# Turning feed-forward tiles, queries and keys on VectorE instead of TensorE, and high-part products first

**Trace summary.** How to read it: one execution, slowest core, us unless ns; L and a number is a source line. 1 busy time by engine, 2 the same in 40 slices (tenths; PEclk the granted TensorE clock), 3 DMA queues, 4 the chain that set the end, 5 groups by cost and what they waited for, 6 DMA issues and landing times.

```text
span 2704.8 us, 36227 instructions
## 1 busy us (share of the span) xinstructions
PE 2687.3 (99%) x12463; PEld 2235.4 (83%) x12463; DVE 1511.8 (56%) x1771; ACT 1363.9 (50%) x1833; POOL 205.6 (8%) x289
## 2 busy tenths in 40 slices
PE   9999999999999999999999999999999999999998
PEld 7888888888888888888888888888888889888887
DVE  6444455666555555554445564445777755546754
ACT  6544456654444444444444654446565445555543
POOL 2100011100000000000000001001110000121200
PEclk9999999999999999999999999999999999999999
DMA  8876666666655555556666766666676666685564
GB/s 303 303 232 217 215 230 208 202 233 213 223 198 191 189 190 186 192 188 204 208 205 199 245 221 221 212 204 230 226 229 226 237 215 217 217 274 199 178 215 163
DMA packets 161745, 585.46 MB, mean 216 GB/s; under 512 B 19200, under 2 KB 19248, under 8 KB 160880
## 3 DMA queue, kind: packets, MB, share of 16 engines
q1 hardware_dynamic: 133632, 485.03, 53.3%
q0 software_dynamic: 27296, 97.99, 10.9%
q10 hardware_dynamic: 720, 1.11, 0.1%
HBM read 542.06 MB, written 43.56 MB: 217 GB/s over the span
## 4 chain that ended last, share of the span: by engine, by line
PE 94%; ACT 2%; DVE 2%; issue 1%; DMA 1%; POOL 0%; SPq 0%; POOLq 0%; ACTq 0%; DVEq 0%
PE acc L718 29%; PE acc L720 29%; PE acc L719 29%; PE turn L751 1%; DVE cv L2113 1%; ACT w_hi L1226 1%; PE turn L1017 1%; ACT dec L1507 1%; DVE w_lo L1728 0%; PE ps_s L1169 0%; PE ps_s L1170 0%; PE ps_y L812 0%; ACT cv L1527 0%; PE ps_y L922 0%; DMA raw<-stream 0%
## 5 line engine op out<-in xcount | busy, mean ns | idle before, releaser
L1728 DVE TENSOR_TENSOR w_lo<-raw,w_hi 128x1024 fp32r<-128x1024 f32 x919 | 1120.7, 1224 | 943.6 <-ACT w_hi L1226 936.3
L1226 ACT ACTIVATE w_hi<-raw 128x1024 fp32r<-128x1024 f32 x919 | 966.5, 1059 | 908.0 <-PE acc L720 861.6
L718 PE MATMUL acc<-w_hi,x_t_hi 128*128 128x512 f32 (+1 forms) x2400 | 952.5, 397 | 0.4
L720 PE MATMUL acc<-w_hi,x_t_lo 128*128 128x512 f32 (+1 forms) x2400 | 933.7, 389 | 0.0
L719 PE MATMUL acc<-w_lo,x_t_hi 128*128 128x512 f32 (+1 forms) x2400 | 932.2, 388 | 0.0
L720 PEld LDWEIGHTS acc<-w_hi,x_t_lo 128*128 128x128 f32 x2400 | 450.4, 188 | 93.3
L718 PEld LDWEIGHTS acc<-w_hi,x_t_hi 128*128 128x128 f32 x2400 | 450.8, 188 | 91.0 <-DVE w_lo L1728 2.3
L719 PEld LDWEIGHTS acc<-w_lo,x_t_hi 128*128 128x128 f32 x2400 | 451.1, 188 | 89.8 <-issue 1.9
L718 PE MATMUL acc<-w_hi,ff_t_hi 128*128 128x512 f32 x352 | 137.3, 390 | 0.0
L720 PE MATMUL acc<-w_hi,ff_t_lo 128*128 128x512 f32 x352 | 137.0, 389 | 0.0
L719 PE MATMUL acc<-w_lo,ff_t_hi 128*128 128x512 f32 x352 | 136.9, 389 | 0.0
(11 more groups left out here) (391 smaller groups left out, 2650.9 us busy)
## 6 DMA issues: line engine op xcount, KB each, us to landing
raw<-stream SPq DMA_DIRECT2D x919, 512.0 KB, 4.2
d_in<-tile POOLq DMA_DIRECT2D x20, 512.0 KB, 3.7
d_ev<-tile POOLq DMA_DIRECT2D x20, 512.0 KB, 4.2
d_x<-tile POOLq DMA_DIRECT2D x16, 512.0 KB, 4.1
xin<-d_x POOLq DMA_DIRECT2D x16, 512.0 KB, 7.1
qkv<-d_in POOLq DMA_DIRECT2D x32, 192.0 KB, 3.5
xin<-x POOLq DMA_DIRECT2D x8, 512.0 KB, 8.4
gates<-d_in POOLq DMA_DIRECT2D x8, 512.0 KB, 5.7
```

Source lines behind the costliest of these rows:

```text
L718: nc.tensor.matmul(out, a_hi, w_hi[:, s, w], start=first and c == 0, stop=False)
L720: mm = nc.tensor.matmul(out, a_lo, w_hi[:, s, w], start=False, stop=last and c == UCH - 1)
L1226: nc.scalar.activation(w_hi[:, u.slot, :], raw[:, u.slot, :], ACT.Copy).then_inc(hi_ready, 1)
L1728: nc.vector.tensor_tensor(w_lo[:, s, :], raw[:, s, :], w_hi[:, s, :].bitcast(F32), ALU.subtract).then_inc(lo_ready, 1)
```

**Timings so far.**

- median of three runs: 2706.95 us (2706.7 to 2707.67)
- the profiled execution, and its span: 2706.35 us, 2704.8 us
- PE busy: 2687.3 us (99%)
- DVE busy: 1511.8 us (56%)
- ACT busy: 1363.9 us (50%)
- POOL busy: 205.6 us (8%)
- granted TensorE clock: 0.999
- DMA: 585.46 MB, mean 216 GB/s

**Reference program.**

```python
# first block
q_sb, k_sb, v_sb, q_ca, k_ca, v_ca, gate_sb, gate_ca = split(rmsnorm(x, g_mix) @ w_in)   # 8 + 8 heads of 128
y_sb = stick_breaking_attention(q_sb, k_sb, v_sb)
y_ca = chunked_relpos_attention(q_ca, k_ca, v_ca, rel_bias)
x = x + (sigmoid(gate_sb) * (y_sb @ w_sb_out) + sigmoid(gate_ca) * (y_ca @ w_ca_out)) @ w_mix_out
g_ff, u_ff = split(rmsnorm(x, g_ffn) @ w_ffn_in)                 # 2 x 5632 columns
x = x + (silu(g_ff) * u_ff) @ w_ffn_out
...
# odd layer of the second block: 16 latent heads, 128 plain and 64 rotated dimensions
q = (rms_norm(c_q, mla_q_norm_w) @ mla_w_uq).reshape(b_, l_, 16, 192)
kv = (rms_norm(c_kv, mla_kv_norm_w) @ mla_w_ukv).reshape(b_, l_, 16, 256)
q_nope, q_rope = q[..., :128], rope(q[..., 128:], positions)
k_nope, v = kv[..., :128], kv[..., 128:]
y_c = causal_block_attention(concat(q_nope, q_rope), concat(k_nope, k_rope), v) * silu(z_c)
```

**Change tried.** Three things. (1) The weights of the projections have their columns put in another order on the host, so that a 32-wide block of two heads' (or of query's and key's, or four chunks') columns lies together in DRAM. GpSimd's queue then loads them with the token's index inside a block of 32 on the partitions, and VectorE's transpose, which turns blocks of 32 x 32 in place, finishes the turn. That is done for the 11 feed-forward tiles, which now go to DRAM and back, for queries and keys of the 16 heads of the first attention, and for the plain part of queries and keys of the 16 latent heads, in pairs. Everything else is turned on TensorE as before. (2) Values are loaded apart from queries and keys. (3) In a unit, TensorE does the eight products with `w_hi` first, and waits for `w_lo` only ahead of the last four.

```diff
         def unit(u, src, chunk, bank, first, last, width=NBW):
-            pe.wait_ge(lo_ready, u.times(1, 1 + RING))
             s = u.slot
+            pe.wait_ge(hi_ready, u.times(1, 1))
             for c in range(UCH):
                 w = slice(c * width, (c + 1) * width)
                 for t in range(TH):
-                    a_hi = src[0][:, chunk + c, t * P:(t + 1) * P]
-                    a_lo = src[1][:, chunk + c, t * P:(t + 1) * P]
                     out = acc[2 * bank + t][:, 0:width]
-                    nc.tensor.matmul(out, a_hi, w_hi[:, s, w], start=first and c == 0, stop=False)
-                    nc.tensor.matmul(out, a_hi, w_lo[:, s, w], start=False, stop=False)
-                    mm = nc.tensor.matmul(out, a_lo, w_hi[:, s, w], start=False,
-                                          stop=last and c == UCH - 1)
+                    for x in range(2):
+                        nc.tensor.matmul(out, src[x][:, chunk + c, t * P:(t + 1) * P], w_hi[:, s, w],
+                                         start=first and c == 0 and x == 0, stop=False)
+            pe.wait_ge(lo_ready, u.times(1, 1 + RING))
+            for c in range(UCH):
+                w = slice(c * width, (c + 1) * width)
+                for t in range(TH):
+                    mm = nc.tensor.matmul(acc[2 * bank + t][:, 0:width], src[0][:, chunk + c, t * P:(t + 1) * P],
+                                          w_lo[:, s, w], start=False, stop=last and c == UCH - 1)
             mm.then_inc(unit_used, 1)
...
 # GpSimd's queue, first attention
-            for t in range(TH):
-                src = heads[j % 2][:, t, :, bass.ds(m, 1), :].rearrange("p m h d -> p m (h d)")
-                pool.dma_start(qkv[j][:, t, :, :], src).then_inc(at_loaded[j], 16)
+            for b in range(HD // SQ):
+                src = d_in[:, bass.ds(m.times(2 * HD, 3072 * (j % 2) + 2 * SQ * b), 2 * SQ)]
+                pool.dma_start(qk_b[j][b * SQ:(b + 1) * SQ, :, :], src.rearrange("(a j) n -> j a n", j=SQ))\
+                    .then_inc(at_loaded[j], 16)
+            src = d_in[:, bass.ds(m.times(HD, 3072 * (j % 2) + 2048), HD)]
+            pool.dma_start(v_h[j][:, :, :], halves(src)).then_inc(at_loaded[j], 16)
...
 # GpSimd's queue, feed-forward
+        for n in range(11):
+            pool.wait_ge(sums_out, B0["ffn"] + 2 * n + 1 + 3)
+            pool.dma_start(halves(d_h), tile[0][:, :, :]).then_inc(cols_in, 16)
+            pool.wait_ge(cols_in, H_MOVES * n + 64 + 16)
+            pool.wait_ge(turned, 2 * (TURN["ffo"] + n))
+            for b in range(P // SQ):
+                pool.dma_start(h_b[b * SQ:(b + 1) * SQ, :, :],
+                               d_h[:, b * P:(b + 1) * P].rearrange("(a j) n -> j a n", j=SQ)).then_inc(cols_in, 16)
+            pool.wait_ge(cols_in, H_MOVES * (n + 1) + 64)
...
 # GpSimd's queue, latent heads (load_q and load_k are four such loads each)
+        for j in range(1, 8):
+            pool.wait_ge(l_qk, j)
+            if j + 1 < 8:
+                load_rope(j + 1)
+            load_q(j)
+            load_k(j)
+            for J in (2 * j + 1, 2 * j + 2):
+                if 2 < J < 16:
+                    load_v(J)
...
 # TensorE, first attention
-                if p == 3 * j:
-                    pe.wait_ge(at_loaded[j], At(0, i, 1).times(32, 32))
-                    pe.wait_ge(at_qk, J.times(1, 1))
-                    for x in range(2):
-                        for t in range(TH):
-                            mm = nc.tensor.transpose(turn[0][:, (2 * x + t) * P:(2 * x + t + 1) * P],
-                                                     qkv[j][:, t, x, :], ident[:, :])
...
 # VectorE, first attention, feed-forward, latent heads
+                if p == 3 * j:
+                    dve.wait_ge(at_loaded[j], At(0, i, 1).times(80, 80))
+                    dve.wait_ge(at_scores, J.times(1, 1))
+                    nc.vector.transpose(qk_t[s][:, :].rearrange("p (x a i) -> p x a i", x=2, i=SQ),
+                                        qk_b[j][:, :, :].rearrange("p a (x i) -> p x a i", x=2))\
+                        .then_inc(at_qk, 1)
...
+            if p == 6:
+                dve.wait_ge(cols_in, At(n, i, 1).times(H_MOVES, 64 + H_MOVES))
+                nc.vector.transpose(h_t[:, :].rearrange("p (c a i) -> p c a i", c=4, i=SQ),
+                                    h_b[:, :, :].rearrange("p a (c i) -> p c a i", c=4)).then_inc(turned, 2)
...
+        def turn_pair(j):
+            dve.wait_ge(at_loaded[0], AT_LOADS + 128 * (j + 1))
+            for x, src in enumerate((q_b, k_b)):
+                last = nc.vector.transpose(lqk[:, :, x, :].rearrange("p s (a i) -> p s a i", i=SQ),
+                                           src[:, :, :].rearrange("p a (s i) -> p s a i", s=2))
+            last.then_inc(l_qk, 1)
```

More of the change, by code:

```diff
@@ L58 @@
 AHEAD = 4
+SQ = 32
 class At:
@@ L140, in program @@
     T0 = WD + 32 * K
-    qkv = [place(f"qkv{s}", [P, TH, 3, HD], F32, T0 + 3 * K * s if s < 2 else WD + 76 * K + 3 * K * (s - 2))
-           for s in range(4)]
+    HEAD_AT = (T0, T0 + 3 * K, WD + 76 * K, WD + 79 * K)
+    qk_b = [place(f"qk_b{s}", [P, TOK // SQ, 2 * SQ], F32, at) for s, at in enumerate(HEAD_AT)]
+    v_h = [place(f"v_h{s}", [P, TH, HD], F32, at + 2 * K) for s, at in enumerate(HEAD_AT)]
     qk_t = [place(f"qk_t{s}", [P, 2 * TOK], F32, T0 + 6 * K + 2 * K * s) for s in range(2)]
@@ L221, in program @@
     kr_t = place("kr_t", [P, 2, TOK], F32, END + 16 * K)
[L222 to L226, removed]
+    lqk, q_b, lrope0 = row_of(
+        XT + 3 * K, ("lqk", [P, 2, 2, TOK], F32), ("q_b", [P, TOK // SQ, 2 * SQ], F32), ("lrope0", [P, TH, P], F32))
+    k_b = place("k_b", [P, TOK // SQ, 2 * SQ], F32, WD + 86 * K)
+    lv = [place(f"lv{n}", [P, TH, HD], F32, XT + at * K) for n, at in enumerate((14, 10, 11))]
     lrope = (lrope0, place("lrope1", [P, TH, P], F32, WD + 74 * K + 512))
-    lkv2 = place("lkv2", [P, TH, 256], F32, WD + 86 * K)
-    lq, lkv, lqk = (lq0, lq1, lq2), (lkv0, lkv1, lkv2), (lqk0, lqk1)
     lr0, lr1, lsm, rswap = row_of(
@@ L334, in program @@
     r_step, r_kr = sem("r_step"), sem("r_kr")
-    l_rot, l_qk_ps, l_qr_ps, l_qk, l_qr, l_scores, l_z, l_max, l_exp, l_inv, l_pt_ps, l_pt, l_y_ps, l_y = (
-        sem(f"l_{n}") for n in ("rot", "qk_ps", "qr_ps", "qk", "qr", "scores", "z", "max", "exp", "inv",
+    l_rot, l_qr_ps, l_qk, l_qr, l_scores, l_z, l_max, l_exp, l_inv, l_pt_ps, l_pt, l_y_ps, l_y = (
+        sem(f"l_{n}") for n in ("rot", "qr_ps", "qk", "qr", "scores", "z", "max", "exp", "inv",
                                 "pt_ps", "pt", "y_ps", "y"))
@@ L658, in _, with load_blocks, load_q, load_k @@
         q_v, kv_v = halves(d_q), halves(d_kv)
-        def load_latent(J):
-            s = J % 3
+        def load_blocks(dst, src, at):
+            for b in range(HD // SQ):
+                w = src[:, at + 2 * SQ * b:at + 2 * SQ * (b + 1)]
+                pool.dma_start(dst[b * SQ:(b + 1) * SQ, :, :], w.rearrange("(a j) n -> j a n", j=SQ))\
+                    .then_inc(at_loaded[0], 16)
+        def load_q(j):
+            load_blocks(q_b, d_q, 2 * HD * j)
+        def load_k(j):
+            load_blocks(k_b, d_kv, 1024 * (j // 2) + 2 * HD * (j % 2))
+        def load_rope(j):
+            if j:
+                pool.wait_ge(at_loaded[3], AT_LOADS + 16 * j)
+            if j >= 2:
+                pool.wait_ge(l_qr_ps, j - 1)
+            pool.dma_start(lrope[j % 2][:, :, :], q_v[:, :, 2048 + P * j:2048 + P * (j + 1)])\
+                .then_inc(at_loaded[3], 16)
+        def load_v(J):
+            if J >= 2:
+                pool.wait_ge(at_loaded[1 + J % 2], AT_LOADS + 16 * (J // 2))
             if J >= 3:
                 pool.wait_ge(l_y_ps, J)
[L665 to L672, removed]
+            at = 1024 * (J // 4) + 512 + HD * (J % 4)
+            pool.dma_start(lv[J % 3][:, :, :], kv_v[:, :, at:at + HD]).then_inc(at_loaded[1 + J % 2], 16)
         for b in range(6):
@@ L683, in _ @@
             store_block(kv_v, "ukv", b, 0, At(b), b % 2)
+            if b == 0:
+                for s in range(2):
+                    pool.wait_ge(tile_moved[s], 16 * (STORED["ukv"] + 1))
+                load_rope(0)
+                load_q(0)
             if b == 2:
@@ L687, in _ @@
                     pool.wait_ge(tile_moved[s], 16 * (STORED["ukv"] + 1 + 1))
-                for J in range(3):
-                    load_latent(J)
+                load_k(0)
+                load_v(0)
+                load_rope(1)
         all_stored(STORED["oout"])
-        for J in range(3, 16):
-            load_latent(J)
+        pool.wait_ge(m_yt_ps, 8)
+        for J in (1, 2):
+            load_v(J)
[7 more added lines that the diff above has]
+                if 2 < J < 16:
+                    load_v(J)
         pool.wait_ge(l_tile, 4)
@@ L851, in residual @@
                     if k == TURN_AT:
-                        if b == 0:
+                        if b:
```

(118 more changed lines are left out.)

46 lines of the change are left out of this document (19 added, 27 removed).

**After the run.** Change in run time: -0.34%.

| | before | after |
|---|---|---|
| median of nine runs | 2707.67 us (2705.83 to 2710.11) | 2697.42 us (2696.14 to 2702.80) |
| ratio | | 0.9966, 95% interval 0.9958 to 0.9975 |
| span of the profiled execution | 2704.8 us | 2696.8 us |
| PE busy | 2687.3 us, 12463 instructions | 2664.5 us, 12247 instructions |
| DVE, POOL busy | 1511.8 us, 205.6 us | 1539.8 us, 290.0 us |

A forecast was written before the change was run, and what follows sets the result against it. TensorE was taken to bound the kernel wherever the change acts. From 2706.95 us, less 23.8 us of transposes and 1 us of order, plus 2 us of latent-head stalls, it came to 2684 us, range 2678 to 2698.

The forecast's parts named there:

- TensorE bounds the kernel, and 216 transposes less at 0.11 us are 23.8 us: Feed-forward, first attention and latent heads: TensorE is the full engine, so removing 216 transposes at 0.11 us saves 23.8 us.
- The feed-forward tiles' way through memory, some 12 us, fits into 16 us: Feed-forward: a store, then four loads, take some 12 us and have 16 us, so they cost nothing.
- High parts first give 1 us: Inside a unit: the new matmul order can give back only TensorE's 2.4 us of waits for low parts; 1 us taken.
- The latent heads lose 2 us in all: Latent heads: issues, landing and transposing take 12 us against 12.8 us until the scores; VectorE's stalls charged 2 us in all.
- The first attention loses nothing: First attention: no loss in the sum, as the latent heads were called tightest; late loads here only in the slower case.
- The strongest way to the other side, loads of 256-byte runs that land late: TensorE waits 4 us or more in seven latent pairs and four first-attention loops, giving 2715 us; slower had chance 0.05.

**Why the prediction was wrong on the size.**

The main cause: the change took about 24 us of transposes off TensorE as forecast, and gave some 19 us of that back in waits for the tiles that VectorE turns, which come late in both attention stages (8.7 us in the first attention, 10.3 us in the latent heads). Turning them earlier in VectorE's program, and issuing the latent loads earlier, with the same transposes and the same loads, took the kernel from 2697.42 to 2678.60 us. The forecast was 2684 us, 23 us less than before; measured were about 10 us less.

- *TensorE bounds the kernel, and 216 transposes less at 0.11 us are 23.8 us.* Right. In the feed-forward stages, where no wait hides it, 88 transposes less made 10.0 us (488.71 to 479.62 and 243.00 to 242.10 us), 0.114 us each; TensorE's busy time fell by 22.8 us in the whole kernel.
- *The feed-forward tiles' way through memory, some 12 us, fits into 16 us.* Right that it fits, but with less room than forecast: three of the eleven tiles came late for VectorE, which waited 2.8 us in all; TensorE never waited.
- *High parts first give 1 us.* Too small. With the old order put back alone the kernel took 2702.24 us, 4.8 us more. Of that, 1.6 us are eight matmuls near the start at nearly half the usual pace, which another run showed with the new order too. The rest, over 3 us, lies 1.2 us before the first unit, 1.5 us in the second block's first layer and 1.0 us round the latent heads. In the first two TensorE waits for low parts; the forecast took the 2.4 us of listed waits as the most that the order could give back, but three units of the second block's first layer each lost 0.3 us to holes of 0.12 to 0.14 us that were not listed. In the latent heads it is the waits for the turned pairs that grew (10.9 against 9.3 us).
- *The latent heads lose 2 us in all.* This is one of the two terms that failed. The forecast set a chain of 12 us, from the release of a values' buffer to the turned pair, against 12.8 us until TensorE wants the scores, which is three quarters of a pair's 17 us. In the trace before, that distance is 11.8 us (from the end of the value matmuls at 2490.71 us to the scores at 2502.52 us), and the change shortened it to 11.0 us, as eight of the removed transposes stood in it. The chain took 12.9 us, with 4.9 us to land where 4 were forecast. And in every second pair the loads were in time, but VectorE came to the transpose late, behind a tile operation that waited for ScalarE. So TensorE stood still in each pair from the third on, 1.3 to 2.0 us by its listed waits. Loads issued earlier took 5.9 us off the stage, and turning the pair before VectorE's tile operation and split 4.4 more: the term was 10.3 us.
- *The first attention loses nothing.* The other term that failed; it was not in the sum at all, since the forecast took the latent heads for the tightest place and charged nothing here. The loads are in time there, and VectorE is busy only 133.74 of 212.34 us. But it does its work in order. Where TensorE and ScalarE turned a head in 0.44 and 0.6 us between other pieces, the transpose now stands behind 2.2 us of the older head's chain and a 1.22 us split, while TensorE waits. Moving it 8.5 us ahead, into 3.9 us in which VectorE sat idle, made the stage 10.5 us shorter and the kernel 7.8 us faster (2689.61 us). As TensorE lost 1.8 us at the same place before the change, waiting for ScalarE's copy of the turned tile, the change's own loss there is 8.7 us. A share of busy time says how much an engine could still do, not when it can do it.
- *The strongest way to the other side, loads of 256-byte runs that land late.* In part for the latent heads: VectorE waited for the keys' loads in four pairs, 7.6 us in all, but the late issue (6.6 us) counted more than the landing (4.9 us), and TensorE lost at most 2.0 us a pair and not 4. Not so in the first attention, where no transpose waited for a load.

The sum with the measured terms: 23.8 us of transposes and 3 to 4 us of order (3.5 taken), less 8.7 and 10.3 us of late tiles, leaves 8.3 us, against 8.0 us between the two spans.

**What to carry to other kernels.**

When work goes from a full engine to one that is half idle, find its exact place in the second engine's program: list what stands before it, add it up from the moment that the last input is there, and compare that with the start of the instruction that needs it, read as a distance between two rows of the trace and not as a share of a mean period, less what the change itself takes out from between them. A piece that waits for nothing but a load belongs ahead of the pieces that wait for other engines, in the idle stretch that their wait leaves. In a queue of issues, a wait that only the last item needs must not stand before the items that are needed first.

**What the runs showed of the hardware.**

- VectorE's transpose of float32 blocks took 0.70 us for 128x512 and 1.24 us for 128x1024, about as long as a two-input operation of that size (1.22 us for 128x1024), even with its blocks read in swapped order. The Trainium skill (VectorE: DVE Perf Modes, section The three transpose paths) says that it turns blocks of 32 x 32 on their own and not a tile of 128 x 128; the kernel agrees, since the loads have to do the swapping of blocks.
- GpSimd issued a load onto 32 partitions in 0.58 us, of 64 KB in 256-byte runs or of 128 KB in 512-byte runs alike, and a load or store of 128 partitions (128 KB, 512 KB) in 0.72 us. The loads of 64 KB landed after a median of 3.0 us (2.2 to 7.7) in the first attention and of 4.7 us (2.6 to 6.4) in the latent heads, where eight of them follow one another.
- The price of TensorE's transposes is their step of 0.11 us and not their listed duration of 0.27 us; the stage lengths agreed within 4% (0.114 us).
- Near the start of a run TensorE's matmuls can go at nearly half the usual pace for some 4 us: steps of 0.43 us and not 0.227, for eight of them in one run with a granted clock of 0.87 in that stretch, and for ten in another where the clock is listed as 1.00. Ahead of them TensorE had run its eight matmuls on `ones` (from 2.90 us, for some 3.7 us) and then waited 2.1 us in the first run and 0.7 us in the second; in the changed kernel it did the same with a wait of 0.8 us, and no such steps came. What sets them off stays open.
